# A shared expert's down products and a gate's rows moved ahead of the expert loop, with a narrower item table

## The chip, the cores and the metric

The kernel runs on one core of a Trainium2 chip. The metric is the device time of one execution in microseconds (us). The engines are TensorE (PE for its products, PEld for its weight loads), VectorE (DVE), ScalarE (ACT), GpSimd (POOL) and SyncE (SP, which here only issues transfers). Sixteen DMA engines move the data.

## The reference, cut to what matters

One layer of a streaming encoder over 512 prompt rows and 64 sample rows of width 1024. After the attention part, each row goes through a mixture of experts: 64 routed experts of inner width 256 of which a row takes six, and one shared expert that every row takes. Their sum is multiplied by a gate (one row for the prompt, one for the sample) and added to the residual; a last normalisation gives the output.

```python
g = jnp.einsum('td,edf->tef', h, p['w_gate'])
u = jnp.einsum('td,edf->tef', h, p['w_up'])
a = jax.nn.silu(g) * u * comb[..., None].astype(h.dtype)
routed = jnp.einsum('tef,efd->td', a, p['w_down'])
shared = (jax.nn.silu(h @ p['w_sg']) * (h @ p['w_su'])) @ p['w_sd']
return routed + shared
...
x = x + g2[:, None] * lax.map(lambda hs: moe_ffn(hs, p), h2)
```

Because the gate multiplies the sum, the shared part may be gated and added to the residual by itself, at another time than the routed part.

## The kernel before, in words

Everything is written out by hand: one instruction list for each engine, and semaphores between them. All values are 32-bit floats, and one 128-row product shows in the trace as two matmul records. The rows stand in five tiles (four of 128, one of 64).

**The table stage.** After the router, rows are sorted into items: an item is up to 64 rows of one expert. The list of item rows is made with products of 0/1 matrices: `OHI` (which item, 123 columns) and `OHP` (which place, 64 columns, times the row's number), six of each for every tile, thirty steps in all. Each step multiplies `OHP` with `OHI` twice, once for each half of the 128 output partitions (line 1116). POOL makes `OHI` of tiles 0 and 2 (line 592), DVE the rest of `OHI` (line 1941) and all of `OHP` (two operations a tile, lines 1944 and 1945). There are two buffers of each. PE runs the steps between two of the four wide products of the shared expert's first half (`shared_in(0)` to `shared_in(3)`, lines 743 and 744). When the table is there DVE makes the indices (`idx_ready`), and POOL starts the indirect transfers that gather an item's rows (line 607) and scatter its results (line 615).

**The expert loop.** For each item PE transposes the rows (line 1128), runs the gate and up products (line 1135, 32 records), transposes the activated result (line 1147) and runs the down products (line 1142, 8 records). The 64 experts' weights, 3 MB each, stream from memory into five buffers. SP issues a refill when PE has finished with a buffer: gate and up (lines 399 and 400) when the expert's last item is through its gate and up products, and down (line 403) when the next expert's first item is through its down product. The wide weights of experts 3 and 4 go into space that `shared_in(3)` reads, so SP waits for its end (line 419). The shared expert's down weights `WSD` are issued right behind them (line 422).

**The shared expert's second half.** Two of five tiles' down products (`shared_out(0)`, `shared_out(1)`, line 1192) run in the middle of the expert loop, after the first four turns of five experts; tiles 2 and 3 run at its end and tile 4 last. They stay in PSUM, in banks 4 to 7. The gate's rows (`on_rows`, line 989: eight transposes for the prompt, eight for the sample) are made at the end of the loop.

**The end.** Each row's six results come back from memory by rank, one 2 MB load for a rank; line 456 issues ranks 5 to 2, lines 459 and 471 ranks 1 and 0. ACT and DVE add some ranks, PE adds the others to the shared products in PSUM with diagonal matrices (`rank_out`, line 1223). DVE then adds both, multiplies with the gate, adds to the residual (`routed`, lines 2020 to 2025) and normalises (line 2004), tile by tile.

Of the kernel before, what the change touches and what calls it, by code (L numbers as in the profile page):

```python
# [15 lines left out]
ALU = mybir.AluOpType  # L16
# [3 lines left out]
P = 128  # L20
D = 1024
KC = D // P
TP, TS = 512, 64
T = TP + TS
TH = T // 2
NT = TP // P + 1
# [12 lines left out]
SLOT = 64  # L39
# [3 lines left out]
ON_PE = [(2, 1), (2, 1, 0), (2, 1, 0), (3, 2, 1, 0)]  # L43
NONE = 1 << 14


def build(nc, x_prompt, x_sample, cache_a_k, cache_a_v, cache_b_k, cache_b_v, c_prompt, c_sample, w_ada, b_ada,
# [3 lines left out]
    with ctx:  # L51
# [173 lines left out]
        OHI = [rt(TOPK, IC) for _ in range(2)]  # L225
        OHP = [rt(TOPK, SLOT) for _ in range(2)]
        WSD = at(oh_base, 2, D)
        EJ = at(a_tmp + 4736, TOPK, NE)

# [16 lines left out]
        def y_row(t, k):  # L246
# [34 lines left out]
            sem, ("mask_ready", "pos_done", "start_ready", "sidx_ready", "rec_ready", "ohi_ready", "ohi_rest", "ohp_ready", "oh_done", "idx_ready"))  # L281
        g2_mm, g2_ready = sem("g2_mm"), sem("g2_ready")
        exp_ld = [sem(f"exp_ld{i}") for i in range(NS)]
        gathered = [sem(f"gathered{i}") for i in range(2)]
# [66 lines left out]
        SDB = [(4, 5), (6, 7), (0, 1), (2, 3), (4, 4)]  # L351
        HALF_TURNS = 4

        def sd_out(t, n):

            return bank[SDB[t][n]][0:P, :] if t < 4 else bank[SDB[t][n]][n * TS:n * TS + TS, :]

        def b_stat(v, h):
# [4 lines left out]
        def _(sp):  # L363
# [38 lines left out]
            def load_down(e, j):  # L402
                sp.dma_start(DN[j], w_down[0, bass.ds(e, 1)].rearrange("e (f p) n -> p (e f) n", p=P)).then_inc(exp_ld[j], 16)
# [12 lines left out]
            sp.wait_ge(start_ready, 1)  # L416
            load_down(4, 4)
            sp.wait_ge(exp_ld[4], 16)
            sp.wait_ge(sg_done, 4)
            load_wide(3, 3)  # L420
            load_wide(4, 4)
            sp.dma_start(WSD, w_sd[0].rearrange("(f p) n -> p f n", p=P)).then_inc(sh_ld, 16)

# [58 lines left out]
        def _(pool):  # L482
# [104 lines left out]
            pool.wait_ge(sidx_ready, 1)  # L587
            for t in (0, 2):
                if t:
                    pool.wait_ge(oh_done, TOPK * (t - 1))  # L590
                for k in range(TOPK):
                    pool.tensor_scalar(OHI[0][:, k, :], ITEMS, COLF[:, t, k:k + 1], None, ALU.is_equal).then_inc(ohi_ready, 1)  # L592

            pool.wait_ge(h2_stored, 16 * NT)
            pool.memset(HG[0], 0.0)
# [58 lines left out]
        def _(pe):  # L654
# [452 lines left out]
            shared_in(1)  # L1107
            for u in range(NT * TOPK):
                t, k = divmod(u, TOPK)
                if t in (0, 2):  # L1110
                    pe.wait_ge(ohi_ready, t // 2 * TOPK + k + 1)
                else:
                    pe.wait_ge(ohi_rest, {1: 1, 3: 2, 4: 3}[t])
                pe.wait_ge(ohp_ready, t + 1)
                for half in range(2):
                    last = pe.matmul(bank[7][half * SLOT:half * SLOT + SLOT, 0:IC], OHP[t % 2][:, k, :], OHI[t % 2][:, k, :], start=(u == 0), stop=(u == NT * TOPK - 1))
                last.then_inc(oh_done, 1)

            pe.wait_ge(sc_ready, 1)
            shared_in(2)  # L1120
            pe.wait_ge(idx_ready, 1)
# [51 lines left out]
            pe.wait_ge(hg_staged, 1)  # L1173
            turn_in()
            pe.wait_ge(wtq_ready, LAM_BASE + 1)
            pe.wait_ge(exp_ld[4], 16)
            def experts(e, count, turns):
# [9 lines left out]

            def shared_out(t):

                r = ROWS[t]  # L1190
                for f, n in ((0, 0), (1, 0), (0, 1), (1, 1)) if t < 4 else ((0, 0), (0, 1), (1, 0), (1, 1)):
                    pe.matmul(sd_out(t, n), SA[:, f, t * P:t * P + r], WSD[:, f, 512 * n:512 * n + 512], start=(f == 0), stop=False)  # L1192
# [16 lines left out]

            pe.wait_ge(hgt_ready, items + 1)  # L1210
            on_rows(40, 0, 0, 1).then_inc(g2_mm, 1)
            pe.wait_ge(yo_ready, items + 2)
            on_rows(40, 1, 2, 3).then_inc(g2_mm, 1)

            def rank_out(t, k):

                pe.wait_ge(diag_ready, t + 1)
                if k:
                    pe.wait_ge(rank_ld[k], RANK_IN[k])
                else:  # L1220
                    pe.wait_ge(yb_ld[t], 16)
                for n in range(2):
                    last = pe.matmul(sd_out(t, n), diag(t, k), y_row(t, k)[:, 512 * n:512 * n + 512], start=False, stop=(k == ON_PE[t][-1]))  # L1223
# [12 lines left out]
            pe.wait_ge(acc_ready, 1)  # L1236
            shared_out(4)
            pe.wait_ge(yb_ld[4], 16)
            for x in range(3):
                for n in range(2):  # L1240
                    last = pe.matmul(sd_out(4, n), WTQ[:, x, :], YQ[:, x, 512 * n:512 * n + 512], start=False, stop=(x == 2))
            last.then_inc(sd_done, 1)

        @block.scalar
        def _(act):
# [241 lines left out]
            act.wait_ge(wtq_done, LAM_BASE + 1)  # L1487
            act.copy(WTQ.rearrange("p x s -> p (x s)"), bank[3][:, 0:3 * TS]).then_inc(wtq_ready, 1)
            act.wait_ge(hgt_done, 1)
            stage(1, 1, 16)  # L1490
# [22 lines left out]

            def gate_rows(s):

                act.wait_ge(g2_mm, s + 1)
                for n in range(2):
                    ins = act.copy(G2[s][:, 512 * n:512 * n + 512], bank[2 * s + n][:, :])
                ins.then_inc(g2_ready, 1)

            gate_rows(0)
            act.wait_ge(rank_ld[5], RANK_IN[5])
            first_term(0)
            gate_rows(1)
            first_term(1)
# [9 lines left out]
        def _(dve):  # L1535
# [401 lines left out]
            for t in range(NT):  # L1937
                if t >= 2:
                    dve.wait_ge(oh_done, TOPK * (t - 1))
                if t not in (0, 2):  # L1940
                    dve.tensor_tensor(OHI[t % 2], ITEMS.unsqueeze(1).to_broadcast([P, TOPK, IC]), COLF[:, t, 0:TOPK].unsqueeze(2).to_broadcast([P, TOPK, IC]),
                                      ALU.is_equal).then_inc(ohi_rest, 1)
                each = [P, TOPK, SLOT]
                chain(dve.tensor_tensor(OHP[t % 2], PLACES.unsqueeze(1).to_broadcast(each), PLF[:, t, 0:TOPK].unsqueeze(2).to_broadcast(each), ALU.is_equal))
                dve.tensor_tensor(OHP[t % 2], OHP[t % 2], RECF[:, t, 0:TOPK].unsqueeze(2).to_broadcast(each), ALU.mult).then_inc(ohp_ready, 1)
            dve.wait_ge(h2_stored, 16 * NT)
            dve.memset(YO[0], 0.0)
# [126 lines left out]
```

## Time and profile before

| | us |
|---|---|
| median of 3 runs | 1103.39 |
| lowest and highest run | 1099.98, 1104.03 |
| the profiled execution | 1102.85 |
| its span in the trace | 1101.1 |

The span is the time between the first and last event of the trace; 1.75 us of the profiled execution lie around it. Its mean granted TensorE clock is 0.989 of full speed.

### The profile page before, as it was taken

The numbers are of one execution on the slowest core, as the hardware profiler recorded it, in microseconds if no ns is written. First come the engines' busy times: TensorE is split into PE (matmuls) and PEld (weight loads), VectorE is DVE, ScalarE is ACT, GpSimd is POOL, SyncE is SP. The second block draws the span as 40 slices with busy tenths as digits, with TensorE's granted clock in tenths as the row PEclk, the third lists the DMA queues.
The fourth block names the chain that finished last, engine by engine and source line by source line (L and its number), as shares of the span: only waits on it lengthen the run. The fifth ranks groups of instructions, "written<-read, shape, count | busy, mean of one in ns | idle before, by whom it ended". The sixth has DMA issues, their size and how long they took to land.

```text
span 1101.1 us, 19316 instructions
## 1 busy us (share of the span) xinstructions
PE 1040.9 (95%) x6471; PEld 609.5 (55%) x6472; DVE 397.4 (36%) x951; ACT 279.4 (25%) x733; POOL 297.8 (27%) x502
## 2 busy tenths in 40 slices
PE   3999999999998999899999989989999999999894
PEld 1677755556666446665555545555555555555541
DVE  3633310665755127642222222222222222222157
ACT  3200003665754005022112111111111112111132
POOL 1000002003431000334444433424344343434312
PEclk9999999999999999999999999999999999999998
DMA  8822245005760006659989999999999999999982
GB/s 331 301 77 77 77 172 183 4 1 218 288 225 1 0 1 264 244 206 412 379 318 406 413 415 415 415 415 411 402 367 369 407 413 413 415 414 414 358 319 96
DMA packets 80516, 304.31 MB, mean 276 GB/s; under 512 B 13478, under 2 KB 15592, under 8 KB 63064
## 3 DMA queue, kind: packets, MB, share of 16 engines
q1 hardware_dynamic: 63480, 268.26, 62.2%
q0 software_dynamic: 16336, 33.08, 8.0%
q10 hardware_dynamic: 656, 2.36, 0.5%
q8 instruction: 30, 0.49, 0.2%
q14 instruction: 14, 0.11, 0.0%
HBM read 290.52 MB, written 33.82 MB: 295 GB/s over the span
## 4 chain that ended last, share of the span: by engine, by line
PE 54%; DMA 7%; DVE 2%; SPq 1%; POOL 1%; ACT 1%; issue 1%; ACTq 0%; POOLq 0%; DVEq 0%
PE bank L1135 26%; PE bank L1142 12%; DMA arena<-in_w_down 7%; PE bank L1057 5%; PE bank L1128 4%; PE bank L1192 1%; PE bank L743 1%; PE bank L744 1%; PE bank L1223 1%; POOL arena L592 1%; PE bank L1147 1%; SPq L400 1%; PE bank L1063 1%; DVE arena L2004 0%; DVE arena L2024 0%
## 5 line engine op out<-in xcount | busy, mean ns | idle before, releaser
L1135 PE MATMUL bank<-arena 128*64 128x256 f32 x2880 | 334.0, 385 | 11.7 <-DMA arena<-in_w_down 11.7
L1135 PEld LDWEIGHTS bank<-arena 128*64 128x64 f32 x2880 | 203.4, 138 | 117.0 <-issue 27.1
L1993 DVE COPY arena<-bank 128x512 f32<-128x512 f32 x90 | 62.3, 692 | 346.8 <-PE bank L1135 346.8
L1142 PE MATMUL bank<-arena 128*64 128x512 f32 x728 | 171.9, 592 | 0.6 <-DVE arena L1986 0.6
L607 POOL DMA_INDIRECT arena<-h_rows,arena x94 | 99.3, 1056 | 85.9 <-POOL arena L604 81.4
L615 POOL DMA_INDIRECT y_rows<-arena x91 | 93.2, 1024 | 83.4 <-POOL arena L612 39.8
L792 PE MATMUL bank<-arena 128*128 128x288 f32 x448 | 108.9, 406 | 0.3 <-DVE arena L1639 0.3
L792 PEld LDWEIGHTS bank<-arena 128*128 128x128 f32 x448 | 85.0, 190 | 24.5 <-issue 1.1
L1501 ACT ACTIVATE arena<-bank 128x128 f32<-128x128 f32 x90 | 25.0, 278 | 269.7 <-PE bank L1135 269.7
L1986 DVE COPY arena<-bank 128x512 f32<-128x512 f32 x91 | 62.9, 692 | 78.2 <-PE bank L1142 78.2
L1142 PEld LDWEIGHTS bank<-arena 128*64 128x64 f32 x728 | 53.0, 137 | 65.0 <-issue 51.6
L1128 PEld LDWEIGHTS bank<-arena 128*128 128x128 f32 x364 | 38.4, 142 | 74.2 <-issue 74.1
L1497 ACT COPY arena<-bank 128x128 f32<-128x128 f32 x90 | 23.9, 266 | 188.4 <-PE bank L1147 188.4
L612 POOL COPY arena<-arena 128x1 uint32 x91 | 16.5, 182 | 174.5 <-DVE arena L1986 174.5
L831 PE MATMUL bank<-arena 128*128 128x512 f32 x128 | 61.4, 611 | 0.9 <-issue 0.6
L1128 PE MATMUL bank<-arena 128*128 128x128 f32 x364 | 59.9, 287 | 2.0 <-issue 2.0
L1471 ACT COPY arena<-arena 128x512 f32<-128x512 f32 x92 | 57.2, 622 | 16.8 <-DMA arena<-h_rows,arena 16.5
L1057 PE MATMUL bank<-arena 128*128 128x512 f32 x128 | 56.8, 607 | 0.0
L517 POOL DMA_DIRECT2D out<-arena x10 | 5.7, 576 | 158.4 <-ACT arena L1295 158.3
L1674 DVE SCALAR_TENSOR_TENSOR arena<-bank,arena 128x288 f32<-128x288 f32 x48 | 21.2, 456 | 60.1 <-PE bank L792 59.8
L1057 PEld LDWEIGHTS bank<-arena 128*128 128x128 f32 x128 | 24.8, 194 | 31.3 <-issue 31.3
L1715 DVE CUSTOM_DVE_ANT_0 arena<-arena,bank 128x128 f32<-128x128 f32 (+4 forms) x40 | 17.9, 484 | 59.9 <-PE bank L885 55.7
(297 smaller groups left out, 1074.1 us busy)
## 6 DMA issues: line engine op xcount, KB each, us to landing
arena<-in_w_gate SPq DMA_DIRECT2D x64, 1024.0 KB, 13.5
arena<-in_w_up SPq DMA_DIRECT2D x64, 1024.0 KB, 16.3
arena<-in_w_down SPq DMA_DIRECT2D x64, 1024.0 KB, 18.0
arena<-in_w_ada SPq DMA_DIRECT2D x8, 2048.0 KB, 11.9
arena<-in_w_in SPq DMA_DIRECT2D x5, 2048.0 KB, 7.9
arena<-in_w_ada SPq DMA_DIRECT2D x8, 1024.0 KB, 17.6
arena<-y_rows SPq DMA_DIRECT2D x4, 2048.0 KB, 18.2
arena<-in_w_out SPq DMA_DIRECT2D x2, 2048.0 KB, 9.7
```

The source lines that it names most:

```text
L607: pool.indirect_dma_start(HG[x], None, h2_halves, bass.IndirectOffsetOnAxis(ap=ICUR[:, x:x + 1], axis=0), bounds_check=2 * T - 1, oob_is_e ...
L615: pool.indirect_dma_start(y_halves, bass.IndirectOffsetOnAxis(ap=ICUR[:, 2 + x:3 + x], axis=0), YO[x], None, bounds_check=2 * T * YK - 1, ...
L792: last = pe.matmul(bank[out][:, 0:TH], left[:, k, c * P:c * P + P], right[:, k, :], start=(first and k == 0), stop=(k == 3), skip_group_ch ...
L831: last = pe.matmul(out[:, :], HT[:, k, t * P:t * P + P], w[:, k, :], start=(k == 0), stop=(k == KC - 1))
L1057: last = pe.matmul(bank[WOB[t][n]][:, :], OT[:, k, t * P:t * P + P], w[n][:, k, :], start=(k == 0), stop=(k == KC - 1))
L1128: last = pe.transpose(bank[1][:, c * P:c * P + P], HGS[:, c * P:c * P + P], IDENT)
L1135: last = pe.matmul(bank[0][n * SLOT:n * SLOT + SLOT, 0:2 * P].rearrange("p (g f) -> p g f", f=P), HGT[:, k % 4, k // 4, :], w[:, :, n * P: ...
L1142: last = pe.matmul(bank[3][n * SLOT:n * SLOT + SLOT, :], AE[:, f, :], DN[j][:, f, 512 * n:512 * n + 512], start=(f == 0), stop=(f == 1))
L1471: act.copy(HGS, HG[x]).then_inc(hg_staged, 1)
L1501: act.activation(SI, bank[0][:, 0:P], ACT.Silu).then_inc(silu_done, 1)
L1986: dve.tensor_copy(YO[x], bank[3][:, :]).then_inc(yo_ready, 1)
L1993: dve.tensor_copy(hgt, bank[1][:, :]).then_inc(hgt_ready, 1)
```

## The change

The table has one product for each step, with 64 output partitions; DVE makes the other half of the indices from the same 64. `OHI` and `OHP` have three buffers. POOL makes three of tile 0's six `OHI` and all of tile 2's, DVE the rest; `OHP` is made by six operations a tile that compare and multiply at once. PE runs the steps of tiles 0 and 1 ahead of `shared_in(2)` and those of tiles 2 to 4 inside it, after two of its eight slices. `WSD` is issued as soon as the table's products are done. The gate's rows are made, and all five tiles of the shared down products run, ahead of the first expert; DVE multiplies them with the gate and adds them to the residual there. `shared_out` and the split of the expert loop are gone, and at the end the rank products open their PSUM groups themselves; two of them stand ahead of the wait for the last item.

```diff
+OH_SPLIT = 3
...
+        OHI.append(at(a_tmp + 3072, TOPK, IC))
+        OHP.append(at(a_tmp + 3072 + TOPK * IC, TOPK, SLOT))
...
+        SX = [at(a_att + 4096 + 4 * 2048 + D * i, D) for i in range(2)]
...
+        def sx_out(t, n):
+
+            return bank[4 + 2 * (t % 2) + n][0:P, :] if t < 4 else bank[4][n * TS:n * TS + TS, :]
...
             load_down(4, 4)
+            sp.wait_ge(oh_done, NT * TOPK)
+            sp.dma_start(WSD, w_sd[0].rearrange("(f p) n -> p f n", p=P)).then_inc(sh_ld, 16)
             sp.wait_ge(exp_ld[4], 16)
             sp.wait_ge(sg_done, 4)
             load_wide(3, 3)
             load_wide(4, 4)
-            sp.dma_start(WSD, w_sd[0].rearrange("(f p) n -> p f n", p=P)).then_inc(sh_ld, 16)
...
-            for t in (0, 2):
-                if t:
-                    pool.wait_ge(oh_done, TOPK * (t - 1))
-                for k in range(TOPK):
-                    pool.tensor_scalar(OHI[0][:, k, :], ITEMS, COLF[:, t, k:k + 1], None, ALU.is_equal).then_inc(ohi_ready, 1)
-
+            for k in range(OH_SPLIT):
+                pool.tensor_scalar(OHI[0][:, k, :], ITEMS, COLF[:, 0, k:k + 1], None, ALU.is_equal).then_inc(ohi_ready, 1)
             pool.wait_ge(h2_stored, 16 * NT)
+            for k in range(TOPK):
+                pool.tensor_scalar(OHI[2][:, k, :], ITEMS, COLF[:, 2, k:k + 1], None, ALU.is_equal).then_inc(ohi_ready, 1)
...
-                for half in range(2):
-                    last = pe.matmul(bank[7][half * SLOT:half * SLOT + SLOT, 0:IC], OHP[t % 2][:, k, :], OHI[t % 2][:, k, :], start=(u == 0), stop=(u == NT * TOPK - 1))
-                last.then_inc(oh_done, 1)
-
+                    pe.matmul(bank[7][0:SLOT, 0:IC], OHP[t % 3][:, k, :], OHI[t % 3][:, k, :], start=(t == 0 and k == 0), stop=(t == NT - 1 and k == TOPK - 1)).then_inc(oh_done, 1)
+
+            one_hots(0)
+            one_hots(1)
             pe.wait_ge(sc_ready, 1)
-            shared_in(2)
+
+            def rest_of_table(k):
+
+                if k == 2:
+                    for t in (2, 3, 4):
+                        one_hots(t)
+
+            wide(WSG, HT, 2, *SGB[2], chunk=rest_of_table).then_inc(sg_done, 1)
             pe.wait_ge(idx_ready, 1)
             shared_in(3)
...
             turn_in()
+            on_rows(40, 0, 0, 2).then_inc(g2_mm, 1)
             pe.wait_ge(wtq_ready, LAM_BASE + 1)
+            pe.wait_ge(hgt_ready, 1)
+            on_rows(40, 1, 1, 3).then_inc(g2_mm, 1)
+            pe.wait_ge(as_ready, 1)
+            pe.wait_ge(sh_ld, 48)
+            for t in range(NT):
+                if t >= 2:
+                    pe.wait_ge(sx_read, t - 1)
+                r = ROWS[t]
+                for f, n in ((0, 0), (1, 0), (0, 1), (1, 1)) if t < 4 else ((0, 0), (0, 1), (1, 0), (1, 1)):
+                    last = pe.matmul(sx_out(t, n), SA[:, f, t * P:t * P + r], WSD[:, f, 512 * n:512 * n + 512], start=(f == 0), stop=(f == 1))
+                last.then_inc(sx_done, 1)
+            pe.wait_ge(g2_ready, 2)
             pe.wait_ge(exp_ld[4], 16)
...
-            with pe.Fori(0, HALF_TURNS) as g:
-                experts(g * NS, NS, g)
-            pe.wait_ge(as_ready, 1)
-            pe.wait_ge(sh_ld, 48)
-            shared_out(0)
-            shared_out(1)
-            with pe.Fori(HALF_TURNS, NE // NS) as g:
+            with pe.Fori(0, NE // NS) as g:
                 experts(g * NS, NS, g)
...
-            pe.wait_ge(hgt_ready, items + 1)
-            on_rows(40, 0, 0, 1).then_inc(g2_mm, 1)
-            pe.wait_ge(yo_ready, items + 2)
-            on_rows(40, 1, 2, 3).then_inc(g2_mm, 1)
...
-            for t in (2, 3):
-                pe.wait_ge(g2_ready, t - 1)
-                shared_out(t)
+            rank_out(0, 2)
+            rank_out(1, 2)
+            pe.wait_ge(hgt_ready, items + 1)
+            pe.wait_ge(yo_ready, items + 2)
             rank_out(3, 3)
-            for t in range(4):
-                rank_out(t, 2)
+            rank_out(2, 2)
+            rank_out(3, 2)
...
+            act.wait_ge(sg_done, 4)
+            gate_rows(0)
+            gate_rows(1)
             act.wait_ge(hgt_done, 1)
             stage(1, 1, 16)
...
-                chain(dve.tensor_tensor(OHP[t % 2], PLACES.unsqueeze(1).to_broadcast(each), PLF[:, t, 0:TOPK].unsqueeze(2).to_broadcast(each), ALU.is_equal))
-                dve.tensor_tensor(OHP[t % 2], OHP[t % 2], RECF[:, t, 0:TOPK].unsqueeze(2).to_broadcast(each), ALU.mult).then_inc(ohp_ready, 1)
...
+                for k in range(TOPK):
+                    ins = dve.tensor_scalar(OHP[t % 3][:, k, :], PLACES, PLF[:, t, k:k + 1], RECF[:, t, k:k + 1], ALU.is_equal, ALU.mult)
+                ins.then_inc(ohp_ready, 1)
...
-            chain(dve.tensor_scalar(IDX[SLOT:P, 1, :], bank[7][SLOT:P, 0:IC], float(NONE + 1), None, ALU.add))
+            chain(dve.tensor_scalar(IDX[SLOT:P, 1, :], bank[7][0:SLOT, 0:IC], float(NONE + 1), None, ALU.add))
...
+            for t in range(NT):
+                r = ROWS[t]
+                dve.wait_ge(sx_done, t + 1)
+                dve.wait_ge(g2_ready, 1 + t // 4)
+                for x in range(2):
+                    c = slice(512 * x, 512 * x + 512)
+                    ins = dve.tensor_tensor(SX[t % 2][0:r, c], sx_out(t, x), G2[t // 4][0:r, c], ALU.mult)
+                ins.then_inc(sx_read, 1)
+                dve.wait_ge(sx_read, t + 1)
+                dve.tensor_tensor(X[0:r, t, :], X[0:r, t, :], SX[t % 2][0:r, :], ALU.add).then_inc(sx_added, 1)
```

## Rows read from the trace of the kernel before

**Rows 1.** The page, busy time of the engines over the span.

```profile
PE 1040.9 (95%) x6471; PEld 609.5 (55%) x6472; DVE 397.4 (36%) x951; ACT 279.4 (25%) x733; POOL 297.8 (27%) x502
```

**Rows 2.** What PE waited for in the expert loop: total us, times, longest.

```profile
PE bank L1135 <- DMA arena<-in_w_down: 11.7, 6, 3.1
```

**Rows 3.** Ten-us stretches: length, busy PE, PEld, DVE, ACT, POOL, clock, DMA share, GB/s.

```profile
460.00:470.00 10.00, 8.80 (x80) 6.97 (x81) 7.28 (x27) 0.00 (x0) 3.69 (x7) 1.00 0.04 16
...
560.00:570.00 10.00, 10.00 (x76) 5.25 (x72) 3.15 (x6) 2.33 (x7) 3.70 (x6) 1.00 0.87 309
...
580.00:590.00 10.00, 10.00 (x82) 5.97 (x82) 2.27 (x4) 1.85 (x5) 3.87 (x7) 1.00 1.01 412
...
660.00:670.00 10.00, 10.00 (x62) 5.32 (x62) 1.58 (x3) 1.36 (x5) 1.24 (x2) 1.00 1.02 417
```

**Rows 4.** What SP's queue waited for from 480 to 575 us.

```profile
SPq L403 <- PE bank L1142: 43.0, 8, 6.2
```

**Rows 5.** PE in order of time, middle of the expert loop: start, us, records [idle before].

```profile
655.96 7.14 PE L1192 MATMUL bank<-arena 128*128 128x512 f32 x16
...
725.09 3.67 PE L1135 MATMUL bank<-arena 128*64 128x256 f32 x32 [1.24 <-DMA arena<-in_w_down]
...
734.28 5.36 PE L1135 MATMUL bank<-arena 128*64 128x256 f32 x32 [3.10 <-DMA arena<-in_w_down]
```

**Rows 6.** PE in order of time, the table's products.

```profile
453.96 4.42 PE L1116 MATMUL bank<-arena 128*64 128x123 f32 x56
...
463.77 1.49 PE L1116 MATMUL bank<-arena 128*64 128x123 f32 x24 [0.91 <-DVE arena L1945]
```

**Rows 7.** The chain that ended last, table stage to first expert: start, us, what.

```profile
451.07 4.64 POOL arena L592 x6
...
456.29 4.82 POOL arena L592 x6
...
480.97 0.33 PE bank L1171 x3
481.30 0.60 PE bank L1128 x4
...
482.63 1.23 issue
...
484.60 3.60 PE bank L1135 x32
```

**Rows 8.** DVE in order of time, table stage.

```profile
447.99 0.19 DVE L1924 TENSOR_SCALAR arena<-arena 128x64 f32<-128x64 f32 x1
...
458.36 0.55 DVE L1944 TENSOR_TENSOR arena<-arena 128x384 f32<-128x384 f32 x1
...
462.48 0.55 DVE L1944 TENSOR_TENSOR arena<-arena 128x384 f32<-128x384 f32 x1
...
482.53 1.54 DVE L1978 TENSOR_TENSOR arena<-arena,bank 128x288 f32<-128x288 f32 x4
```

**Rows 9.** The chain that ended last, after the last expert.

```profile
1050.91 1.03 PE bank L989 x8
...
1060.31 10.31 PE bank L1223 x24
```

**Rows 10.** The last of line 456's four loads (rank 2): its issue and landing.

```profile
L456 SPq DMA_DIRECT2D arena<-y_rows x1: 367/367/367, 1048.5 to 1048.5; - x1
...
DMA to landing us min/median/max: 10.5/10.5/10.5
```

**Rows 11.** DVE and PE in order of time, the end.

```profile
1066.78 1.28 DVE L2009 SCALAR_TENSOR_TENSOR arena<-arena 128x1024 f32<-128x1024 f32 x1 [2.65 <-DMA arena<-y_rows]
1070.71 1.28 DVE L2020 TENSOR_TENSOR arena<-arena,bank 128x512 f32<-128x512 f32 x2 [2.65 <-PE bank L1223]
...
1080.84 1.94 PE L1192 MATMUL bank<-arena 128*64 128x512 f32 x8
```

**Rows 12.** DMA issues: KB each, median us to landing.

```profile
arena<-in_w_shared_down SPq DMA_DIRECT2D x1, 1024.0 KB, 14.9
```

More of the change, by code:

```diff
@@ L226, in build @@
         OHP = [rt(TOPK, SLOT) for _ in range(2)]
+        OHI.append(at(a_tmp + 3072, TOPK, IC))
+        OHP.append(at(a_tmp + 3072 + TOPK * IC, TOPK, SLOT))
+        assert 3072 + TOPK * (IC + SLOT) <= 4224
         WSD = at(oh_base, 2, D)
+        SX = [at(a_att + 4096 + 4 * 2048 + D * i, D) for i in range(2)]
+        assert a_att + 4096 + 4 * 2048 + 2 * D <= oh_base
         EJ = at(a_tmp + 4736, TOPK, NE)
@@ L282, in build @@
         g2_mm, g2_ready = sem("g2_mm"), sem("g2_ready")
+        sx_done, sx_read, sx_added = sem("sx_done"), sem("sx_read"), lam_bc
         exp_ld = [sem(f"exp_ld{i}") for i in range(NS)]
@@ L351, in build @@
         SDB = [(4, 5), (6, 7), (0, 1), (2, 3), (4, 4)]
-        HALF_TURNS = 4
         def sd_out(t, n):
             return bank[SDB[t][n]][0:P, :] if t < 4 else bank[SDB[t][n]][n * TS:n * TS + TS, :]
+        def sx_out(t, n):
+            return bank[4 + 2 * (t % 2) + n][0:P, :] if t < 4 else bank[4][n * TS:n * TS + TS, :]
         def b_stat(v, h):
@@ L1107, in _, with one_hots @@
             shared_in(1)
[L1108 to L1113, printed above, removed]
-                pe.wait_ge(ohp_ready, t + 1)
-                for half in range(2):
-                    last = pe.matmul(bank[7][half * SLOT:half * SLOT + SLOT, 0:IC], OHP[t % 2][:, k, :], OHI[t % 2][:, k, :], start=(u == 0), stop=(u == NT * TOPK - 1))
-                last.then_inc(oh_done, 1)
-            pe.wait_ge(sc_ready, 1)
-            shared_in(2)
+            def one_hots(t):
+                pe.wait_ge(ohp_ready, t + 1)
+                for k in range(TOPK):
+                    if t == 0 and k < OH_SPLIT:
+                        pe.wait_ge(ohi_ready, k + 1)
+                    elif t == 2:
+                        pe.wait_ge(ohi_ready, OH_SPLIT + k + 1)
+                    elif k == (OH_SPLIT if t == 0 else 0):
+                        pe.wait_ge(ohi_rest, {0: 1, 1: 2, 3: 3, 4: 4}[t])
+                    pe.matmul(bank[7][0:SLOT, 0:IC], OHP[t % 3][:, k, :], OHI[t % 3][:, k, :], start=(t == 0 and k == 0), stop=(t == NT - 1 and k == TOPK - 1)).then_inc(oh_done, 1)
+            one_hots(0)
+            one_hots(1)
+            pe.wait_ge(sc_ready, 1)
+            def rest_of_table(k):
[3 more added lines that the diff above has]
+            wide(WSG, HT, 2, *SGB[2], chunk=rest_of_table).then_inc(sg_done, 1)
             pe.wait_ge(idx_ready, 1)
@@ L1186, in experts @@
                     lo, hi = hi, after
[L1188 to L1192, printed above, removed]
-            with pe.Fori(0, HALF_TURNS) as g:
-                experts(g * NS, NS, g)
-            pe.wait_ge(as_ready, 1)
-            pe.wait_ge(sh_ld, 48)
-            shared_out(0)
-            shared_out(1)
-            with pe.Fori(HALF_TURNS, NE // NS) as g:
+            with pe.Fori(0, NE // NS) as g:
                 experts(g * NS, NS, g)
@@ L1222, in rank_out @@
                 for n in range(2):
-                    last = pe.matmul(sd_out(t, n), diag(t, k), y_row(t, k)[:, 512 * n:512 * n + 512], start=False, stop=(k == ON_PE[t][-1]))
+                    last = pe.matmul(sd_out(t, n), diag(t, k), y_row(t, k)[:, 512 * n:512 * n + 512], start=(k == ON_PE[t][0]), stop=(k == ON_PE[t][-1]))
                 if k == ON_PE[t][-1]:
                     last.then_inc(sd_done, 1)
-            for t in (2, 3):
-                pe.wait_ge(g2_ready, t - 1)
-                shared_out(t)
+            rank_out(0, 2)
+            rank_out(1, 2)
+            pe.wait_ge(hgt_ready, items + 1)
+            pe.wait_ge(yo_ready, items + 2)
             rank_out(3, 3)
-            for t in range(4):
-                rank_out(t, 2)
+            rank_out(2, 2)
+            rank_out(3, 2)
             for t in range(4):
@@ L1236, in _ @@
             pe.wait_ge(acc_ready, 1)
-            shared_out(4)
             pe.wait_ge(yb_ld[4], 16)
@@ L1240, in _ @@
                 for n in range(2):
-                    last = pe.matmul(sd_out(4, n), WTQ[:, x, :], YQ[:, x, 512 * n:512 * n + 512], start=False, stop=(x == 2))
+                    last = pe.matmul(sd_out(4, n), WTQ[:, x, :], YQ[:, x, 512 * n:512 * n + 512], start=(x == 0), stop=(x == 2))
             last.then_inc(sd_done, 1)
@@ L1488, in _, with gate_rows @@
             act.copy(WTQ.rearrange("p x s -> p (x s)"), bank[3][:, 0:3 * TS]).then_inc(wtq_ready, 1)
+            def gate_rows(s):
+                act.wait_ge(g2_mm, s + 1)
+                for n in range(2):
+                    ins = act.copy(G2[s][:, 512 * n:512 * n + 512], bank[s + 2 * n][:, :])
+                ins.then_inc(g2_ready, 1)
+            act.wait_ge(sg_done, 4)
+            gate_rows(0)
+            gate_rows(1)
             act.wait_ge(hgt_done, 1)
@@ L1512, in first_term @@
                 act.activation(y_row(t, 5), y_row(t, 5), ACT.Copy, scale=W6[:, t, 5:6]).then_inc(yb_first, 1)
[L1514 to L1521, printed above, removed]
             act.wait_ge(rank_ld[5], RANK_IN[5])
             first_term(0)
-            gate_rows(1)
             first_term(1)
@@ L1937, in _ @@
             for t in range(NT):
[L1938 to L1941, printed above, removed]
-                                      ALU.is_equal).then_inc(ohi_rest, 1)
-                each = [P, TOPK, SLOT]
-                chain(dve.tensor_tensor(OHP[t % 2], PLACES.unsqueeze(1).to_broadcast(each), PLF[:, t, 0:TOPK].unsqueeze(2).to_broadcast(each), ALU.is_equal))
-                dve.tensor_tensor(OHP[t % 2], OHP[t % 2], RECF[:, t, 0:TOPK].unsqueeze(2).to_broadcast(each), ALU.mult).then_inc(ohp_ready, 1)
-            dve.wait_ge(h2_stored, 16 * NT)
+                if t >= 3:
+                    dve.wait_ge(oh_done, TOPK * (t - 2))
+                if t != 2:
+                    lo = OH_SPLIT if t == 0 else 0
+                    each = [P, TOPK - lo, IC]
+                    dve.tensor_tensor(OHI[t % 3][:, lo:TOPK, :], ITEMS.unsqueeze(1).to_broadcast(each), COLF[:, t, lo:TOPK].unsqueeze(2).to_broadcast(each),
+                                      ALU.is_equal).then_inc(ohi_rest, 1)
+                else:
+                    dve.wait_ge(h2_stored, 16 * NT)
+                for k in range(TOPK):
+                    ins = dve.tensor_scalar(OHP[t % 3][:, k, :], PLACES, PLF[:, t, k:k + 1], RECF[:, t, k:k + 1], ALU.is_equal, ALU.mult)
+                ins.then_inc(ohp_ready, 1)
             dve.memset(YO[0], 0.0)
```

## The prediction, made before the changed kernel ran

> **What bounds the kernel now.** I read the page first: PE is busy for 95% of the span [rows 1], so it looks as if any work that PE is spared, or made to do elsewhere, counts one to one. The waits of PE in the expert loop say otherwise. PE waits 11.7 us there, and always for weights [rows 2]. The ten-us stretches then show three kinds of time. Before 580 us the DMA engines move less than they can (309 GB/s from 560 to 570) while PE is busy all the time [rows 3], and SP's queue waits for PE to let go of a buffer, 43.0 us for the down weights alone [rows 4]: PE sets the pace and the transfers follow it. From 580 on they move 412 to 417 GB/s [rows 3], and now PE waits for them, last at 725.09 and 734.28, 1.24 and 3.10 us [rows 5]: here the weights set the pace. What an edit is worth depends on which of the two it falls in. The middle pair of shared products begins at 655.96 and takes 7.14 us [rows 5], in the second kind.
>
> Last I read the chain that ended last at both edges of the loop, for the order in which things are ready there [rows 7, 9].
>
> **The table stage.** The products take from 453.96 to 463.77 + 1.49 = 465.26, so 11.3 us for thirty steps [rows 6]. The last six steps are 24 records in 1.49 us, 0.248 us a step. A step of before is two products on the two halves of the output partitions, so that is 0.062 us a record of 123 columns, 0.5 ns a column; the full-width product takes 7.14 / 16 = 0.446 us for 512, 0.87 ns a column [rows 5, 6]. The halves thus run beside each other, and a step with one half saves nothing: I keep 0.248. Its bounds are 0.124 (a half at the price of its records) and 0.316 (the first fourteen steps with their waits, 4.42 / 14) [rows 6]. Thirty steps are 7.45 us of work; 11.3 - 7.45 = 3.85 us of the stage are waits, for POOL's and DVE's matrices. That is what the third buffers and the new order can save.
>
> Do they? POOL starts at 451.07 and takes 4.82 / 6 = 0.80 us each [rows 7]: three by 453.5, before PE comes, and six more by 458.3. DVE now makes `OHP` by six operations of 64 columns; the nearest row is 0.19 us [rows 8], so 1.15 a tile, as much as the two of 0.55 or more that they replace. `OHI` at 0.55 us for 384 columns is 1.06 for the 738 of tiles 1, 3 and 4 and half of that for tile 0; its five tiles take 9.5 us, from 451 to 460.5. PE does tiles 0 and 1 by 457.0, two slices of the wide product by 459 (sixteen slices of two such products lie between 465.26 and 480.97, 0.98 each), tiles 2 and 3 by 462 and tile 4 by 463.5. Nothing is late. So the four wide products end 3.85 us earlier, at 480.97 - 3.85 = 477.1 [rows 7]. Bounds: no gain at all, and 3.85 + 30 x 0.124 = 7.6.
>
> The early load of `WSD` costs nothing: it is issued at about 463.5, when the DMA engines are nearly idle (16 GB/s from 460 to 470 [rows 3]), and even if it took the 14.9 us that it took behind others [rows 12] it would land by 478.4; it is read at 480.3. If that cover went, it would hold up the first tile. The indices and gathers come earlier, but the first expert waits for neither.
>
> **What now stands ahead of the first expert.** Before, the first item's big products start at 484.60, 3.63 us after the wide products' end [rows 7]. After: the small transposes and the first item's, 0.33 + 0.60, until 478.05. Then PE makes the gate's rows, 2 x 1.03 = 2.06 [rows 7, 9]; beside that DVE copies the turned item (0.73, from 481.90 to 482.63) and multiplies the shared activations, 1.54 [rows 7, 8], which ends at 480.3 and is what the first shared product waits for. Four tiles at 7.14 / 2 = 3.57 and the sample's at 1.94 are 16.2 us [rows 5, 11], until 496.5. DVE needs 1.28 for a tile's two products with the gate and as much for the sum [rows 11], less than 3.57, so PE doesn't wait for PSUM. Then the sequencer's 1.23 us and the 0.74 of the second transposes [rows 7]: the first expert's products start at 498.5. The shift is 498.5 - 484.6 = **+13.9 us**. It would be 12.7 if the 1.23 hid behind the last shared products. Expert 3's and 4's wide weights are issued 3.85 us earlier and have landed by then, which helps nobody, as PE set the pace in that stretch anyway: the shift passes whole to 580, and with it every refill that SP issues.
>
> **What is given back in the middle.** From 580 on the weights' landing times are counted from those refills, so they are 13.9 us late too. PE no longer does the 7.14 us at 656, and comes that much earlier to the experts of 725 and 734. But it waited there already. Its wait of 4.34 us becomes about 11.4, and the gain is **0**. The bounds are 0 and 7.1.
>
> **What is given back at the end.** Before, 1060.31 - 1050.91 = 9.40 us lie between the last down product and the first rank product: the gate's rows, ACT's copy of them and the shared products of tiles 2 and 3 [rows 9]. After, the rank products could start at once, but the first needs rank 2, issued at 1048.5 and landing 10.5 us later, at 1059.0 [rows 10]. So they start 1.3 us earlier, and the same six rank products (10.31) stand ahead of tile 0's end. DVE, which sets everything after that, can't start on tile 0 before 1066.78 + 1.28 = 1068.06 for rank 0 [rows 11], against 1070.71 now. I take **-1.3**, with bounds 0 and -2.65.
>
> **The sum.** 1102.85 + 13.9 + 0 - 1.3 = 1115.5 us against the profiled execution, which lies 0.5 below the median of the runs; that is 1.1% slower. Half a per cent, 5.5 us, is about what a measurement of this kernel can tell from no change.
>
> **The rivals.**
>
> *POOL and DVE get in each other's way (slower still).* DVE's scalar operations are new beside POOL's. If each waited out the POOL operation under way, nine POOL operations (until 458.3) would let nine of DVE's through; tile 1's set would be ready at about 459 instead of 455, PE would stand 3.5 to 4 us, and the table stage's gain would be gone: 1115.5 + 3.85 = 1119.3. Against it: the trace has a two-input operation of DVE at 0.55 us beside POOL and at 0.55 after POOL was through [rows 7, 8]. For it: that was another kind of operation. The Trainium skill, SBUF — State Buffer, section "Who interferes with whom", says that DVE's scalar operations in a two-port mode and its operations with two SBUF inputs share ports with GpSimd, and that the later one blocks for the whole of the other; on the second kind the rows disagree here, and on the first no row speaks.
>
> *The middle's gain is kept.* If PE set the pace through 725 and 734, the 7.1 us would count: 1108.4. The two waits of rows 5 speak against it, and the 417 GB/s beside them [rows 3].
>
> *PE's work is all that counts (not slower).* With the 95% of rows 1 taken at its word, the middle gives 7.1 and the end the whole 9.40: 1102.85 + 13.9 - 7.1 - 9.4 = 1100.3. It decides if no weight and no rank is late behind PE, so if PE's waits in the loop stay at the 11.7 us of before or less. Rows 2, 5 and 10 each speak against it.
>
> *The weights set the pace from the first expert on (faster).* Then the start of expert 3's load would count, 3.85 us earlier, and with the end's gain the time would be 1097.7. The 309 GB/s and SP's waits [rows 3, 4] exclude it nearly.
>
> **How the numbers follow.** The forecast has 0.70, with its own range 1111 to 1118 from the bounds of the table, of the 1.23 us and of the end; the ports 0.12, the middle's gain 0.08, PE's work alone 0.06, the weights alone 0.04. The first two are slower by more than 0.5%, 0.82; the next two lie within it, 0.14; the last is faster, 0.04. The range of 8 in 10 runs from 1107 (the middle's gain kept, with a bit of the table's bounds) to 1120 (the ports); what is left out is the last two and a little on either side.
>
> **What would show it.** In the profile of the changed kernel: the table's products with hardly an idle time, and the fourth wide product ending near 477; L1135's first record near 498; busy PE but only about 300 GB/s before some 594; PE's wait for weights in the loop up from 11.7 to about 19 us, with the growth near 740 and 748; the last expert about 14 us later; the first rank product some 8 us after the last down product and waiting for rank 2. The prediction is wrong if PE's wait for weights doesn't grow, if the first expert starts before 494, or if the rank products start right behind the last item.

## The result, and the profile after

The changed kernel takes **1115.04 us** (median of 4 runs, 1114.43 to 1116.85), the kernel before beside it 1102.93 (4 runs, 1099.98 to 1104.03): a ratio of **1.0117** [1.0101, 1.0133], slower. The profiled execution took 1115.17 us, its span is 1113.4. The forecast of 1115.5 is met, in part by luck: two of its terms are off, in opposite directions. The section on the prediction's steps takes them apart.

The page first, the busy time of the engines:

```profile
PE 1045.2 (94%) x6411; PEld 612.3 (55%) x6412; DVE 411.9 (37%) x987; ACT 279.3 (25%) x733; POOL 297.6 (27%) x499
```

Against [rows 1] PE has 4.3 us more busy time with 60 instructions fewer. The 60 are the second halves of the table, thirty steps of two records each; what makes the busy time larger stands further down, in the loop.

The chain that ended last, from the table to the first expert (start, us, what):

```profile
452.63 2.77 PE bank L1129 x24
...
457.54 3.95 PE bank L1129 x36
...
475.26 0.33 PE bank L1192 x3
475.59 0.60 PE bank L1149 x4
...
476.82 1.55 DVE arena L2001 x4
...
478.42 15.88 PE bank L1207 x40
494.30 0.59 PE bank L1149 x4
494.88 0.11 PE bank L1168
494.99 3.60 PE bank L1156 x32
```

Read it against [rows 6, 7] by two stretches. From the table's first product to the end of the wide products it was 453.96 to 480.97, 27.0 us; it is 452.63 to 475.26, 22.6 us: **-4.4**. From there to the first big product it was 480.97 to 484.60, 3.63 us; it is 475.26 to 494.99, 19.73 us: **+16.1**. The 15.88 us of L1207, the shared products, are nearly all of that. Behind them no "issue" (time in which the engine waited for nothing that the profile shows) stands ahead of the first expert, where 1.23 us of it stood in [rows 7].

Who makes the table's matrices is seen in DVE's and POOL's order of time (start, us, records [idle before]):

```profile
449.92 1.59 DVE L1968 TENSOR_SCALAR arena<-arena 128x64 f32<-128x64 f32 x6
...
458.39 1.42 DVE L1968 TENSOR_SCALAR arena<-arena 128x64 f32<-128x64 f32 x6
...
482.16 1.29 DVE L2009 TENSOR_TENSOR arena<-bank,arena 128x512 f32<-128x512 f32 x2 [3.79 <-PE bank L1207]
```

```profile
449.66 2.04 POOL L600 TENSOR_SCALAR arena<-arena 128x123 f32<-128x123 f32 x3 [20.71 <-DVE arena L1955]
451.68 4.99 POOL L603 TENSOR_SCALAR arena<-arena 128x123 f32<-128x123 f32 x6
```

DVE's six new operations run from 449.92 to 451.51, all of them beside POOL's first three, 0.27 us each. The last six, at 458.39, when POOL is through with its matrices, take 1.42 us, 0.24 each. POOL's six take 4.99 us, where they took 4.82 in [rows 7]. PE has no wait in the table stage. At 482.16 DVE waits for PE's shared products, not PE for DVE.

Next the expert loop. What PE waited for in it (total us, times, longest), then the line of its big products (records, busy us, mean ns, idle before):

```profile
PE bank L1156 <- DMA arena<-in_w_down: 12.7, 7, 3.7
```

```profile
L1156 PE MATMUL bank<-arena 128*64 128x256 f32 x2880 | 339.2, 389 | 12.7 <-DMA arena<-in_w_down 12.7
```

The wait is 1.0 us more than the 11.7 of [rows 2]. The same 2880 products are 5.2 us more, against this line of the page of before:

```profile
L1135 PE MATMUL bank<-arena 128*64 128x256 f32 x2880 | 334.0, 385 | 11.7 <-DMA arena<-in_w_down 11.7
```

PE in order of time, in the middle of the loop, and the ten-us stretches there (columns as in [rows 3]; the seventh is the granted clock), show where these 5.2 us arise:

```profile
655.58 6.36 PE L1156 MATMUL bank<-arena 128*64 128x256 f32 x32 [3.70 <-DMA arena<-in_w_down]
...
708.81 5.36 PE L1156 MATMUL bank<-arena 128*64 128x256 f32 x32 [2.32 <-DMA arena<-in_w_down]
...
744.73 6.16 PE L1156 MATMUL bank<-arena 128*64 128x256 f32 x32 [3.70 <-DMA arena<-in_w_down]
```

```profile
570.00:580.00 10.00, 10.00 (x74) 5.30 (x72) 3.15 (x6) 2.24 (x7) 3.71 (x6) 1.00 0.86 306
...
590.00:600.00 10.00, 10.00 (x80) 5.73 (x78) 2.27 (x4) 1.85 (x5) 3.87 (x7) 1.00 1.02 415
...
650.00:660.00 10.00, 6.30 (x33) 3.52 (x31) 1.15 (x3) 0.79 (x3) 2.54 (x5) 0.71 1.02 417
...
740.00:750.00 10.00, 6.30 (x33) 3.91 (x33) 0.69 (x1) 0.78 (x2) 2.47 (x4) 0.66 1.02 414
...
1060.00:1070.00 10.00, 0.59 (x4) 0.00 (x0) 6.75 (x6) 5.49 (x13) 2.93 (x3) 0.69 0.78 286
1070.00:1080.00 10.00, 9.27 (x18) 4.18 (x19) 4.12 (x4) 0.00 (x0) 0.00 (x0) 0.80 1.01 392
```

Thirty-two big products take 3.67 us in this view when PE hasn't waited (3.60 in the chain). Right after these three waits of 2.3 to 3.7 us they take 5.36 to 6.36, as once in [rows 5], and the granted clock of the two stretches of ten us is 0.71 and 0.66: part of each ran at the lower of TensorE's two levels, 1.2 instead of 2.4 GHz. So these three waits cost their own length and 1.7 to 2.7 us more each. Not every wait of this length does; the kernels with the end by tile show two that didn't. The last two lines are the end of the kernel, where the same happens once more. The rise from about 306 to 415 GB/s is complete in the stretch from 590 (343 GB/s from 580), ten us later than in [rows 3].

The end: the chain that ended last, then PE and DVE in order of time.

```profile
1058.16 12.44 DMA arena<-y_rows
1070.73 12.21 PE bank L1241 x24
...
1083.64 0.69 DVE arena L2053
```

```profile
1058.65 1.94 PE L1163 MATMUL bank<-arena 128*64 128x512 f32 x8 [0.62 <-DVE arena L2019]
1070.73 22.49 PE L1241 MATMUL bank<-arena 128*128 128x512 f32 x48 [10.15 <-DMA arena<-y_rows]
```

```profile
1083.03 1.29 DVE L2053 TENSOR_TENSOR arena<-arena,bank 128x512 f32<-128x512 f32 x2 [4.40 <-PE bank L1241]
```

PE is through with the last down product at 1060.59 and stands still for 10.15 us, until rank 2 has landed. Before, the gate's rows and the shared products filled 9.40 us of that place [rows 9]. The first 24 records of the rank products then take 12.21 us, not 10.31 [rows 9], at a granted clock of 0.69 and 0.80. DVE waits 4.40 us for them, 2.65 in [rows 11]. From the last down product's end to the end of these records it was 19.71 us and is 22.35: **+2.6**. What follows them is as long as before, 30.4 us.

The five differences in the two profiled spans: -1.4 ahead of the table, -4.4 table, +16.1 shared products, -0.7 loop, +2.6 end, in sum the 12.3 us between 1101.1 and 1113.4 to within 0.1.

### The profile page after: what moved, and what is told of

Read it like the earlier page. It is cut to its first block, busy times and chain, and to the rows that moved or that the text cites. A ratio compares the mean times of both kernels' runs of the same rounds, so it can differ in the third digit from the quotient of the medians.

```text
span 1113.4 us, 19211 instructions
## 1 busy us (share of the span) xinstructions
PE 1045.2 (94%) x6411; PEld 612.3 (55%) x6412; DVE 411.9 (37%) x987; ACT 279.3 (25%) x733; POOL 297.6 (27%) x499
## 4 chain that ended last, share of the span: by engine, by line
PE 55%; DMA 8%; DVE 2%; SPq 2%; ACT 1%; issue 1%; POOL 0%; ACTq 0%; POOLq 0%; DVEq 0%
PE bank L1156 26%; PE bank L1163 12%; DMA arena<-in_w_down 7%; PE bank L1067 5%; PE bank L1149 4%; PE bank L753 1%; PE bank L1207 1%; PE bank L754 1%; DMA arena<-y_rows 1%; PE bank L1241 1%; PE bank L1168 1%; PE bank L1073 1%; PE bank L1129 1%; SPq L413 0%; SPq L409 0%
## 5 line engine op out<-in xcount | busy, mean ns | idle before, releaser
L1156 PE MATMUL bank<-arena 128*64 128x256 f32 x2880 | 339.2, 389 | 12.7 <-DMA arena<-in_w_down 12.7
L1156 PEld LDWEIGHTS bank<-arena 128*64 128x64 f32 x2880 | 206.1, 139 | 120.5 <-issue 31.8
L1163 PEld LDWEIGHTS bank<-arena 128*64 128x64 f32 x728 | 52.9, 137 | 65.1 <-issue 51.6
```

Of the source, the lines that this page charges most:

```text
L1156: last = pe.matmul(bank[0][n * SLOT:n * SLOT + SLOT, 0:2 * P].rearrange("p (g f) -> p g f", f=P), HGT[:, k % 4, k // 4, :], w[:, :, n * P: ...
L1163: last = pe.matmul(bank[3][n * SLOT:n * SLOT + SLOT, :], AE[:, f, :], DN[j][:, f, 512 * n:512 * n + 512], start=(f == 0), stop=(f == 1))
```

## The experiments

The kernel before ran again beside the first four kernels (median 1102.38 of 23 runs) and beside the last two (1102.72 of 13).

**The table alone.** The kernel before with the third buffers, the new split of the matrices between POOL and DVE and the single product per step; the shared products and the gate's rows stay where they were.

```diff
+        OHI.append(at(a_tmp + 3072, TOPK, IC))
+        OHP.append(at(a_tmp + 3072 + TOPK * IC, TOPK, SLOT))
...
-                for half in range(2):
-                    last = pe.matmul(bank[7][half * SLOT:half * SLOT + SLOT, 0:IC], OHP[t % 2][:, k, :], OHI[t % 2][:, k, :], start=(u == 0), stop=(u == NT * TOPK - 1))
+                    pe.matmul(bank[7][0:SLOT, 0:IC], OHP[t % 3][:, k, :], OHI[t % 3][:, k, :], start=(t == 0 and k == 0), stop=(t == NT - 1 and k == TOPK - 1)).then_inc(oh_done, 1)
...
+                    ins = dve.tensor_scalar(OHP[t % 3][:, k, :], PLACES, PLF[:, t, k:k + 1], RECF[:, t, k:k + 1], ALU.is_equal, ALU.mult)
```

> Only the new table; the shared expert's down products and the gate's rows stay where they were (two tiles in the middle, the rest at the end). Theory A (PE sets the pace from the first expert to about 580 us, the weights after that, rank 2's load at the end): what the first expert gains passes whole to the end, and the changed kernel's table stage is 4.4 us shorter than before's (22.6 against 27.0 us from the first table product to the end of the fourth wide product), so about 4.4 us faster than before, ratio 0.996, with PE's wait for weights in the loop unchanged near 11.7 us. Rival B (the stream of weights paces the whole loop): its start moves by the same 4.4 us as it hangs on the fourth wide product, so the same time, but PE's wait would grow. Rival C (the first expert waits for something else, the gathers or the sequencer): less than 2 us faster.

Measured: 1096.84 us (12 runs, 1092.97 to 1101.41), ratio **0.9955** [0.994, 0.997]. Its chain in the table stage:

```profile
452.36 2.78 PE bank L1122 x24
...
457.27 3.96 PE bank L1122 x36
...
475.01 0.33 PE bank L1185 x3
...
478.62 3.60 PE bank L1149 x32
```

What its PE waited for in the expert loop (total us, times, longest):

```profile
PE bank L1149 <- DMA arena<-in_w_down: 9.6, 5, 2.2
```

The table stage is 22.65 us long, as in the changed kernel, and the first expert stands 3.61 us behind it, as in the kernel before. So the table gives 4.4 us in the stage, and 5.5 in the medians, with an interval from 3.3 to 6.6. It is a gain that the change as a whole hides, and this kernel is faster than both. Rival C, less than 2 us, falls. Rival B wanted a longer wait for weights; it is 9.6 us against 11.7.

**The shared products alone.** The kernel before with all the rest of the change and the old table.

```diff
+            on_rows(40, 0, 0, 2).then_inc(g2_mm, 1)
...
+            pe.wait_ge(hgt_ready, 1)
+            on_rows(40, 1, 1, 3).then_inc(g2_mm, 1)
+            pe.wait_ge(as_ready, 1)
+            pe.wait_ge(sh_ld, 48)
+            for t in range(NT):
...
-            shared_out(0)
-            shared_out(1)
-            with pe.Fori(HALF_TURNS, NE // NS) as g:
+            with pe.Fori(0, NE // NS) as g:
```

> Only the move of the shared down products and the gate's rows ahead of the first expert; the table as before. Theory A: the first expert starts about 16 us later than before, the middle gives back 1 at most, the end costs 2.5 more than before: 17 us slower than before, ratio 1.015 to 1.016. Rival D (PE's work is all that counts): 16 later, 7.1 back in the middle, 9.4 at the end, so within 1 us of before.

Measured: 1120.71 us (4 runs, 1120.15 to 1121.89), ratio **1.0164** [1.0145, 1.0184]. The chain:

```profile
481.25 0.33 PE bank L1178 x3
...
484.41 15.88 PE bank L1193 x40
...
500.98 3.60 PE bank L1142 x32
...
1062.49 11.67 DMA arena<-y_rows
```

From the end of the wide products to the first expert it is 19.73 us, to the hundredth what the changed kernel has. The move costs 18.3 us in the medians by itself. The front makes up 16.1 of them, and the end is 53.5 us long from the last down product, 3.3 more than in the kernel before. That is 19.4, so what the middle gave back is about 1 us and not 7.1. With the 5.5 of the table that makes +12.8, against 12.1 measured for both. Rival D, that all that counts is PE's work, would have this move cost nothing, and falls.

**The middle alone.** The kernel before without its two tiles' shared products in the middle of the loop. The shared expert is then missing in prompt tiles 0 and 1, and the first rank product of each of the two opens its PSUM group.

```diff
             pe.wait_ge(as_ready, 1)
             pe.wait_ge(sh_ld, 48)
-            shared_out(0)
-            shared_out(1)
```

> The kernel before with the two tiles' shared products in the middle of the expert loop left out (the shared expert is missing in prompt tiles 0 and 1; nothing else is changed). PE does 7.1 us less work at 656 us. Theory A: no time is gained, within 1 us of before; PE's waits for weights near 725 and 734 and the slower clock behind them take up the 7.1 us. Rival D: 7 us faster, ratio 0.9935, PE's wait for weights unchanged.

Measured: 1102.79 us (12 runs, 1100.24 to 1104.72), ratio **0.9999** [0.9987, 1.0011]. Taking 7.14 us of PE's work [rows 5] out of the middle gives nothing that 12 runs can tell; the interval allows 1.4 us. The loop's line shows where most of it goes, and PE in order of time how:

```profile
L1135 PE MATMUL bank<-arena 128*64 128x256 f32 x2880 | 338.4, 389 | 14.5 <-DMA arena<-in_w_down 14.5
```

```profile
484.86 5.34 PE L1135 MATMUL bank<-arena 128*64 128x256 f32 x32
...
645.68 5.15 PE L1135 MATMUL bank<-arena 128*64 128x256 f32 x32 [2.45 <-DMA arena<-in_w_down]
...
700.96 6.51 PE L1135 MATMUL bank<-arena 128*64 128x256 f32 x32 [3.33 <-DMA arena<-in_w_down]
...
735.53 3.67 PE L1135 MATMUL bank<-arena 128*64 128x256 f32 x32 [1.58 <-DMA arena<-in_w_down]
```

Against [rows 2] and the loop's line of before, 2.8 us more are waits and 4.4 more are products. But 1.7 of the 4.4 lie in the first expert (first row: 5.34 us instead of 3.67), far ahead of the place where work was taken out, and have nothing to do with it. So 5.5 of the 7.1 us are found behind that place, 2.8 in waits and 2.7 in products; most of the rest is a loop that is 1.2 us shorter from the second item on, which is less than profiles scatter. In the second and third row the products behind waits of 2.45 and 3.33 us take 5.15 and 6.51, in the fourth, behind 1.58, they take 3.67. The Trainium skill, TensorE: Matmul & The Clock Gate, section "HAM oscillation — how this bites in real kernels", has TensorE fall back to the lower clock when it waits for transfers between bursts of products; the granted clocks of 0.66 to 0.71 in the changed kernel's stretches agree, but two waits of 3.29 and 3.67 us, shown with the last kernels below, left the clock at 1.00, and the measurement decides.

**A warm end.** The changed kernel with eleven products ahead of the first rank product whose result nobody reads, so that PE is not idle while rank 2 is on its way.

```diff
+            for _ in range(11):
+                pe.matmul(bank[0][:, :], ONES, WSD[:, 0, 0:512], start=True, stop=True)
             rank_out(0, 2)
```

> The changed kernel with eleven products of 512 columns, whose result nobody reads, on PE between the last expert's down product and the first rank product, where it stood idle for 10.1 us waiting for rank 2. Theory A with the clock: the idle time costs the clock, the first 24 rank records took 12.21 us with a granted clock of 0.80 in their stretch against 10.31 before, and DVE waits 4.4 us for them: 1.9 us faster than the changed kernel, ratio to before near 1.010. Rival E (rank 2's late landing alone makes the end 2.6 us longer): no change.

Measured: 1115.47 us (5 runs, 1112.70 to 1118.88), ratio 1.0123 [1.0102, 1.0143], against 1.0117 for the changed kernel: the gain of 1.9 us can't be told in the time, which by itself fits rival E as well. The chain shows the mechanism:

```profile
1060.42 9.65 PE bank L1246 x22
1070.07 10.31 PE bank L1241 x24
```

With PE busy until rank 2 is there, the 24 records take 10.31 us again, and the stretch from the last down product's end to the end of the span is 50.4 us, against 52.8 in the changed kernel and 50.2 in the one before. Of the 2.4 us between the first two 1.9 are these records; the other 0.5 are an earlier landing of rank 2. That the clock made the rank products longer is shown in the trace; that it is worth 1.9 us of the median is not.

**The end by tile, without and with the move.** Two kernels that order the rank products by tile, so that DVE can start on tile 0 sooner: one on the table alone, one on the changed kernel (its core is the same).

```diff
-            rank_out(3, 3)
             for t in range(4):
-                rank_out(t, 2)
-            for t in range(4):
-                for k in ON_PE[t][-2:] if t else (1,):
+                for k in ON_PE[t]:
                     rank_out(t, k)
```

> The new table with the shared products in their old places, as in the table-only kernel, and at the end the rank products in the order of the tiles, so that tile 0 has its two after 3.5 us and not after 10.3. Theory A (at the end DVE's chain after tile 0 is what counts, and it can start when rank 0 has come, some 17 us after the last down product, but had to wait until 19.7 for PE): 2.6 us faster than the table-only kernel, ratio to before about 0.993. Rival F (PE's last products or the later tiles set the end): the same as the table-only kernel, 0.9955.

> The changed kernel with the rank products in the order of the tiles. Theory A: PE still stands idle until rank 2 has come, 10 us after the last down product, and its clock is still low, but tile 0 is through after 4 us more; DVE starts when rank 0 has come, about 18 us after the last down product and not 22.4: 4.3 us faster than the changed kernel, ratio to before about 1.008. Rival G (the shared products ahead of the first expert cost less than thought and the long end is the real price): then the time falls to within 5 us of the kernel before. Rival F: no change, 1.012.

Both expectations of a gain miss. On the table alone 1097.26 us (8 runs, 1095.71 to 1099.10), ratio 0.9954 [0.9938, 0.997], no better than the 0.9955 without it. On the changed kernel 1114.89 (6 runs, 1111.44 to 1117.52), ratio 1.0105 [1.0082, 1.0129]; the 4.3 us expected aren't there, and the time isn't within 5 us of the kernel before, as rival G had it. PE and DVE in order of time, the first of the two:

```profile
1058.51 19.12 PE L1237 MATMUL bank<-arena 128*128 128x512 f32 x44 [2.69 <-DMA arena<-y_rows]
```

```profile
1065.72 1.28 DVE L2034 TENSOR_TENSOR arena<-arena,bank 128x512 f32<-128x512 f32 x2 [0.86 <-PE bank L1237]
...
1077.67 1.29 DVE L2034 TENSOR_TENSOR arena<-arena,bank 128x512 f32<-128x512 f32 x2 [1.87 <-PE bank L1237]
```

And PE in the second:

```profile
1071.63 3.75 PE L1241 MATMUL bank<-arena 128*128 128x512 f32 x4 [7.45 <-DMA arena<-y_rows]
...
1077.30 22.02 PE L1241 MATMUL bank<-arena 128*128 128x512 f32 x44 [1.92 <-DMA arena<-y_rows]
```

Tile 0's second product needs rank 1, which lands behind rank 2. So 44 of 48 records wait for it (2.69 and 1.92 us), and then nothing of the later tiles has been done ahead: DVE has tile 0 about 3.4 us sooner on the table alone, and waits for tile 1 and tile 3 instead. The stretch from the last down product's end to the span's end is 49.2 us instead of 50.2, and 51.4 instead of 52.8. PE's last products set the end in place of its first, as rival F had it.

PE in the expert loop of the first of the two:

```profile
639.07 3.67 PE L1149 MATMUL bank<-arena 128*64 128x256 f32 x32 [3.29 <-DMA arena<-in_w_down]
...
728.10 3.67 PE L1149 MATMUL bank<-arena 128*64 128x256 f32 x32 [3.67 <-DMA arena<-in_w_down]
```

Behind these two waits, as long as those of the changed kernel, the products take 3.67 us, and the granted clock is 1.00 during the waits and behind them. So the length of a wait alone doesn't decide whether the clock falls.

## Why the prediction was right, and where it was wrong

**The table: right, 0.55 small.** Forecast -3.85, the waits alone; the stage lost 4.4. No wait of PE is left, as forecast. What was off is the size of a step: 60 records in 2.77 + 3.95 = 6.72 us are 0.224 us a step, not 0.248, which is 0.7 us over thirty steps. The step "a step with one half saves nothing" holds all the same. In the trace the last six steps of before begin a pair of records every 0.107 us, and the changed kernel's begin a single record every 0.107 us: 0.21 us a step with two halves and with one. The 0.248 also holds the start and end of a run of products, shared by only six steps, and it was taken for all thirty.

**The shared products ahead of the first expert: right in kind, 1.7 us too dear.** From the wide products' end to the first expert 21.4 us were forecast (477.1 to 498.5), 19.73 measured. The start of the shared products came out (3.2 us behind the wide products, 3.16 measured). The 1.23 us of "issue" that the prediction put behind them is the step that failed: nothing of it is left, which the prediction had as its lower bound, 12.7, and behind the shared products stand 0.69 us to the first big product instead of about 2. They themselves took 15.88 us, not 16.2. With the table's 0.55 the shift of the first expert by the change is 16.1 - 4.4 = 11.7 us, not 13.9, and below that bound too. In the profile it is 10.4, since the table already began 1.4 us earlier there. That part is scatter: the warm-end kernel and the changed kernel by tile have the same front and start their first big product at 496.0 and 496.8, 1.1 and 1.9 us later than 494.9.

**The middle: right in its gain, wrong in how it looks.** The gain is 0 to within 1.4 us, measured by itself. But PE's wait was to grow from 11.7 to about 19 us, and it grew to 12.7. The step that failed is the one that took all the time PE is early as waiting: 5.2 us of it lie in products at a lower clock behind the waits. By the prediction's own mark, that it is wrong if the wait doesn't grow, the wait alone can't decide: it is 9.6 to 14.9 us over the eight profiles, so 1.0 us more says nothing. Busy time and wait together grew by 6.2. The prediction also read the waits at 725 and 734 as the last ones. The trace of before has two more, 1.91 and 2.00 us at 1020.88 and 1028.97, so the weights set the pace nearly to the loop's end.

**The end: wrong, in sign.** Forecast -1.3, measured +2.6, and outside the bounds of 0 and -2.65. The order of things was right: the rank products wait for rank 2, issued 2.4 us ahead of the last down product's end as before. Two sizes were off. Rank 2 landed 12.44 us after its issue, not 10.5: +1.9. And the step "the same six rank products (10.31)" took the duration over from a PE that came to them from work, whereas now it came from 10.15 us of idling: 12.21, another +1.9. -1.3 + 1.9 + 1.9 = 2.5. The landing is different in each profile: 10.5 and 10.7 in the kernel before and the one without the middle, 11.6 to 12.4 in the table alone, the shared products alone, the warm end and the changed kernel, 10.7 and 9.7 in the two kernels with the end by tile. What makes it so I have not found out. The table alone, with the old end, has 12.1, and the changed kernel by tile, with the new one, has 9.7, so the new end doesn't explain it, and this part of the miss may be scatter.

So the total was met by luck: 2.2 us too much in front stood against 3.9 too little at the end, and 2.1 of scatter (1.4 ahead of the table, 0.7 in the loop) took off the rest. A loop's length in one profile tells no more than that: from the first big product to the last down product it is 560.6 to 565.4 us over the eight profiles, 564.4 in the kernel before and 563.7 in the changed one, and the table alone, with the 7.14 us in its middle, has the shortest.

**The rivals.** *POOL and DVE* did not cost the table stage its gain. The Trainium skill, SBUF — State Buffer, section "Who interferes with whom", has the later of the two block for the whole of the other's operation where both need the shared ports; here DVE's six operations were over in 1.59 us beside three of POOL's, and POOL's six took 4.99 instead of 4.82. No block of the length of an operation is seen; the 0.27 us of one of DVE's, against 0.24 when POOL was through, leaves room for some 0.03 us each. Whether these operations need the shared ports no run here shows. *The middle's gain kept* falls with the ratio of 0.9999. *PE's work is all that counts* falls with the same run and with the shared products alone. *The weights set the pace from the first expert* falls with the last of these too: an expert that starts 16 us later made the kernel 18 us slower.

## What to carry to other kernels

In a loop that first runs at the pace of PE and later at that of its weights, work has two prices. Ahead of the loop it shifts everything behind it, the refills included: the five tiles' products and the gate's rows cost some 16 us here. In the second part 7.1 us of the same products cost nothing that the runs could tell. So ask of each place what a removal there would give before work is moved from it; here two tiles were moved from the free place, and the rest from the end, where PE had to wait for rank 2 anyway, to the dear one, and only the table that came with them was a gain. When a change takes the work away that filled a wait, allow for the lower clock behind that wait: it made 24 rank records 12.21 us long instead of 10.31 here, but it doesn't follow every wait.

## What the hardware showed that was not expected

PE waited for weights 53 times in the expert loops of the eight profiles. Of the 28 waits of 1.98 to 3.91 us, 20 made the next thirty-two products 5.15 to 6.54 us long instead of 3.67, and 8 did not, among them the two of 3.29 and 3.67 us shown above. Behind the 25 shorter ones, up to 1.91 us, they took 3.67. What tells the 20 from the 8 no run here shows.

Two products on the two halves of the output partitions run beside each other: the records of a pair and those of a single product both follow each other every 0.107 us, so the second half costs nothing that the trace can tell.
